# Second phase of a hybrid encoder layer: z, skip and gated row with tokens on partitions, sums of squares by ScalarE's accumulator

## What was changed

z is projected with tokens on partitions: the token tile is the stationary operand, the z weight moves, a block is 128 tokens by 512 channels. Both forms have 128 rows by 512 columns; the last z group, of 256 tokens, is 4 blocks of 512 columns in place of 8 of 256, so the z blocks of the second phase end at tile 29. The skip's four diagonal matmuls go into the inner product's accumulation. VectorE adds the carried part and then multiplies by `silz` in SBUF, the gated row is turned by four matmuls against the identity, and the turned row is copied out of PSUM by VectorE for the first half and by ScalarE for the second. The Gram matmuls and `diag` are gone: ScalarE squares the row of 1024 and accumulates. The diff, cut:

```diff
--- before.py
+++ after.py
@@ -696,8 +696,8 @@
                     else:
                         pe.wait_ge(silz_ready, zb - 1)
                     for kk in range(8):
-                        ins = nc.tensor.matmul(R2[:, zb % 2 * 512:zb % 2 * 512 + 512], lhsT=Wz[:, kk, zb * 128:(zb + 1) * 128], rhs=xT[1][:, kk, :],
-                                               start=(kk == 0), stop=(kk == 7))
+                        ins = nc.tensor.matmul(R2[:, zb % 2 * 512:zb % 2 * 512 + 512], lhsT=xT[1][:, kk, zb // 2 * 128:zb // 2 * 128 + 128],
+                                               rhs=Wz[:, kk, zb % 2 * 512:zb % 2 * 512 + 512], start=(kk == 0), stop=(kk == 7))
                     z_full.inc(ins)
 
                 for h in range(8):
@@ -886,11 +886,9 @@
                         for zb in ZS[h]:
                             act.wait_ge(z_full, zb + 1)
                             act.wait_ge(mix_full, 64)
-                            silz_ready.inc(nc.scalar.activation(out=silz0[:, zb, :], in_=R2[:, zb % 2 * 512:zb % 2 * 512 + 512], func=AF.Silu))
+                            silz_ready.inc(nc.scalar.activation(out=xh1[:, zb // 2, zb % 2 * 512:zb % 2 * 512 + 512], in_=R2[:, zb % 2 * 512:zb % 2 * 512 + 512], func=AF.Silu))
             conv_out(106)
             conv_out(107)
-
-        silz0 = xh1[:].rearrange("p i n -> p (i n)").rearrange("p (k t) -> p k t", t=512)
 
         def fill_of(s, v):
             return ring[RING.index((s, v)) % 4]
@@ -1391,7 +1389,7 @@
 
         Wo = sb("Wo", (128, 16, D), BF16)
         aT = [sb("aT%d" % i, (128, 8, 256), BF16) for i in range(2)]
-        silz = [b[:].rearrange("p i n -> p (i n)").rearrange("p (k t) -> p k t", t=512) for b in (xh1, HN)]
+        silz = [xh1[:], HN[:]]
         diagD = sb("diagD", (128, 8, 128), BF16)
         Mt = [sb("Mt%d" % i, (128, 2048), BF16) for i in range(2)]
         CBm = [sb("CBm%d" % i, (128, 2, 128), BF16) for i in range(2)]
@@ -1401,7 +1399,7 @@
         hSb = [sb("hSb%d" % i, (128, D), BF16) for i in range(NS)]
         cdj = sb("cdj", (128, NS, 8), F32)
         ye = [sb("ye%d" % i, (128, 512), F32) for i in range(2)]
-        yb = [sb("yb%d" % i, (128, 512), BF16) for i in range(2)]
+        yb = [sb("yb%d" % i, (128, D), BF16) for i in range(2)]
         bT = [sb("bT%d" % i, (128, 8, 128), BF16) for i in range(2)]
         XR = [sb("XR%d" % i, (128, D), F32) for i in range(3)]
 
...
@@ -1487,11 +1483,12 @@
             pe.wait_ge(ug_ready, 72)
 
             def z_block(m, zb, B, read, b):
-                T, (xb, n) = ntok(m), z_buffer(m)
+                xb, n = z_buffer(m)
                 pe.wait_ge(ld_xT[xb], n)
                 pe.wait_ge(*read[b])
                 for k in range(8):
-                    ins = nc.tensor.matmul(B[b][:, 0:T], lhsT=Wz[:, k, zb * 128:(zb + 1) * 128], rhs=xT[xb][:, k, 0:T], start=(k == 0), stop=(k == 7))
+                    ins = nc.tensor.matmul(B[b], lhsT=xT[xb][:, k, zb // 2 * 128:zb // 2 * 128 + 128], rhs=Wz[:, k, zb % 2 * 512:zb % 2 * 512 + 512],
+                                           start=(k == 0), stop=(k == 7))
                 z_full.inc(ins)
                 read[b] = (silz_ready, 8 * m + zb + 1)
 
@@ -1520,11 +1517,16 @@
 
                 f, r = t // 2, t % 2
                 pe.wait_ge(*read_Y[0])
+                pe.wait_ge(diag_set, g + 1)
+                for q in range(4):
+                    k = 4 * g + q
+                    nc.tensor.matmul(R2[:, q * 128:(q + 1) * 128], lhsT=xbc[f % 2][:, k, 128 * r:128 * r + 128], rhs=diagD[:, k, :], start=(q == 0),
+                                     stop=False, skip_group_check=True)
                 pe.wait_ge(M_ready, 2 * t + g + 1)
                 for q in range(8):
                     hd_ = 8 * g + q
                     ins = nc.tensor.matmul(R2[:, q * 64:(q + 1) * 64], lhsT=Mt[t % 2][:, hd_ * 128:(hd_ + 1) * 128],
-                                           rhs=xtok[f % 2][:, r, hd_ * 64:(hd_ + 1) * 64], start=True, stop=True)
+                                           rhs=xtok[f % 2][:, r, hd_ * 64:(hd_ + 1) * 64], start=False, stop=(q == 7), skip_group_check=True)
                 yd_full.inc(ins)
                 pe.wait_ge(*read_Y[1])
                 for n, tq in states(t):
@@ -1540,19 +1542,12 @@
 
             def turn(t, g):
 
-                f, r = t // 2, t % 2
-                tk = slice(128 * r, 128 * r + 128)
-                pe.wait_ge(diag_set, g + 1)
-                pe.wait_ge(ydd_ready, 2 * t + g + 1)
+                pe.wait_ge(row_ready, 2 * t + g + 1)
                 for q in range(4):
-                    k = 4 * g + q
-                    nc.tensor.matmul(R2[:, q * 128:(q + 1) * 128], lhsT=diagD[:, k, :], rhs=xbc[f % 2][:, k, tk], start=(q == 0), stop=False,
-                                     skip_group_check=True)
-                for q in range(4):
-                    ins = nc.tensor.matmul(R2[:, q * 128:(q + 1) * 128], lhsT=yb[g][:, q * 128:(q + 1) * 128], rhs=identB[:], start=False, stop=(q == 3),
-                                           skip_group_check=True)
+                    c = 512 * g + q * 128
+                    ins = nc.tensor.matmul(R2[:, q * 128:(q + 1) * 128], lhsT=yb[t % 2][:, c:c + 128], rhs=identB[:], start=True, stop=True)
                 yT_full.inc(ins)
-                read_Y[0] = (b_ready, 2 * t + g + 1)
+                read_Y[0] = (bA_ready, t + 1) if g == 0 else (bB_ready, t + 1)
 
             def state(t):
                 f, r = t // 2, t % 2
@@ -1576,14 +1571,6 @@
                     st_full.inc(ins)
                     read_P[g] = (h_done, h_add(n, g))
 
-            def gram(t, b):
-                pe.wait_ge(b_ready, 2 * t + 2)
-                pe.wait_ge(*read_Q[b])
-                for k in range(8):
-                    ins = nc.tensor.matmul(Q[b][:, 0:128], lhsT=bT[t % 2][:, k, :], rhs=bT[t % 2][:, k, :], start=(k == 0), stop=(k == 7))
-                gram_full.inc(ins)
-                read_Q[b] = (diag_ready, t + 1)
-
             def out_a(t, c):
                 f, r = t // 2, t % 2
                 pe.wait_ge(ld_wo[0], 32)
@@ -1597,6 +1584,8 @@
 
             def out_b(t, c):
                 pe.wait_ge(ld_wo[1], 32)
+                pe.wait_ge(bA_ready, t + 1)
+                pe.wait_ge(bB_ready, t + 1)
                 pe.wait_ge(*read_O[c])
                 for k in range(8):
                     ins = nc.tensor.matmul(O[c], lhsT=bT[t % 2][:, k, :], rhs=Wo[:, 8 + k, c * 512:(c + 1) * 512], start=(k == 0), stop=(k == 7))
@@ -1636,7 +1625,7 @@
                     decay(t + 1, 3, 0)
                 if t < 34:
                     turn(t, 0)
-                if t < 32 and t != 3:
+                if t < 30 and t != 3:
                     m, zb = (1, 2 * t + 2) if t < 3 else (t // 4 + 1, 2 * (t % 4))
                     z_block(m, zb, P, read_P, 0)
                     z_block(m, zb + 1, P, read_P, 1)
@@ -1644,7 +1633,6 @@
                     inner(t, 1)
                 if t >= 1:
                     out_a(t - 1, 1)
-                    gram(t - 1, 1)
                 if t < 32:
                     state(t)
                 elif t < 34:
@@ -1664,10 +1652,10 @@
 
         def act_scan():
             def silu_z(m, zb, B):
-                T = ntok(m)
                 act.wait_ge(z_full, 8 * m + zb + 1)
-                act.wait_ge(b_ready, max(0, 8 * (m - 1)))
-                silz_ready.inc(nc.scalar.activation(out=silz[m % 2][:, zb, 0:T], in_=B[:, (zb % 2) * 512:(zb % 2) * 512 + T], func=AF.Silu))
+                act.wait_ge(row_ready, max(0, 8 * (m - 1)))
+                silz_ready.inc(nc.scalar.activation(out=silz[m % 2][:, zb // 2, zb % 2 * 512:zb % 2 * 512 + 512],
+                                                    in_=B[:, (zb % 2) * 512:(zb % 2) * 512 + 512], func=AF.Silu))
 
             def lexp(t, g):
                 b = (g + 1) % 2
@@ -1684,10 +1672,16 @@
 
             def rstd2(t):
                 src, dst, ready = sg2[t % 2], rs2[t % 2], rs2_ready
-                act.wait_ge(diag_ready, t + 1)
+                act.wait_ge(row_ready, 2 * t + 2)
                 act.wait_ge(xb_ready, max(0, 2 * (t - 1)))
+                act.wait_ge(act_own, act_own.inc(nc.scalar.activation(out=junkB[:], in_=yb[t % 2][:], func=AF.Square, accum_out=src)))
                 act.wait_ge(act_own, act_own.inc(nc.scalar.activation(out=dst, in_=src, func=AF.Ln, scale=1.0 / 1024, bias=epsc)))
                 ready.inc(nc.scalar.activation(out=dst, in_=dst, func=AF.Exp, scale=-0.5))
+
+            def b_half1(t):
+                act.wait_ge(yT_full, 2 * t + 2)
+                act.wait_ge(b_full, max(0, 2 * (t - 1)))
+                bB_ready.inc(nc.scalar.copy(out=bT[t % 2][:, 4:8, :], in_=v3(R2[:, 0:512], 128)))
 
             def final(t):
                 act.wait_ge(xb_ready, 2 * t + 2)
...
@@ -1732,6 +1726,8 @@
                     rstd2(t - 1)
                 if t + 1 < 32:
                     state_copy(t + 1)
+                if t < 34:
```

(40 more changed lines are left out.)

## The program it belongs to

```python
y, h_last = ssd_scan(xs, dt, a, bm, cm, h0, chunk)
y = (y + xs * d_skip[:, None]).reshape(bsz, seqlen, D_B)      # D_B = 1024, skip per head of 64 channels
y = rms_norm(y * jax.nn.silu(z), norm_w)                       # mean square over the 1024 channels
y = x + jnp.concatenate([a_out, b_out], axis=-1) @ w_out       # b_out is that y
```

## The kernel as it stood

| | |
|---|---|
| time, median of 3 runs | 1143.58 us |
| the profiled execution | 1142.43 us |
| its span, slowest core | 1141.1 us (all cores 1126.8 to 1141.1) |
| TensorE busy | 1077.9 us, 94% |
| VectorE busy | 938.6 us, 82% |
| ScalarE busy | 678.2 us, 59% |
| GpSimd busy | 372.2 us, 33% |

### Profiler output for the unedited kernel

How to read it: one execution, slowest core, us unless ns; L and a number is a source line. 1 busy time by engine, 2 the same in 40 slices (tenths; PEclk the granted TensorE clock), 3 DMA queues, 4 the chain that set the end, 5 groups by cost and what they waited for, 6 DMA issues and landing times.

```text
span 1141.1 us, 22748 instructions; the slowest of 8 cores (1126.8 to 1141.1 us)
## 1 busy us (share of the span) xinstructions
PE 1077.9 (94%) x6744; PEld 556.0 (49%) x6744; DVE 938.6 (82%) x1382; ACT 678.2 (59%) x1200; POOL 372.2 (33%) x321
## 2 busy tenths in 40 slices
PE   5998899999999999999999679999999999999986
PEld 4443444444444444444456334555555555555553
DVE  3588888988888898968898648888888888889886
ACT  5675748475574846546565445666666666666642
POOL 4513424233242333424435322222222222222350
PEclk9999999999999999999999879999999999999999
DMA  7999873545454453534782875656566777666754
GB/s 222 247 159 185 218 209 106 175 135 139 159 141 159 124 168 111 150 97 106 181 190 95 211 214 133 205 145 199 161 183 153 201 182 200 161 168 176 176 186 130
DMA packets 215894, 190.03 MB, mean 167 GB/s; under 512 B 87745, under 2 KB 190189, under 8 KB 213566
## 3 DMA queue, kind: packets, MB, share of 16 engines
q1 hardware_dynamic: 198766, 171.80, 54.2%
q0 software_dynamic: 17008, 16.78, 9.5%
HBM read 114.78 MB, written 70.41 MB: 162 GB/s over the span
## 4 chain that ended last, share of the span: by engine, by line
PE 80%; DVE 6%; ACT 4%; issue 4%; DMA 3%; SPq 1%; DVEq 0%; ACTq 0%; POOL 0%; POOLq 0%
PE R L687 28%; PE MO L1602 10%; PE MO L1593 10%; PE R L1494 8%; PE R L648 5%; PE R L649 5%; DVE acc L1035 3%; PE R L1515 2%; DMA XF<-rd 1%; PE R L1526 1%; PE R L1549 1%; PE R L1536 1%; PE R L1552 1%; PE R L1583 1%; PE MO L721 1%
## 5 line engine op out<-in xcount | busy, mean ns | idle before, releaser
L1035 DVE SCALAR_TENSOR_TENSOR acc<-raw,cst,acc 128x512 f32<-128x512 bf16 (+1 forms) x324 | 300.0, 928 | 47.3 <-ACT raw L843 19.1
L1156 POOL TENSOR_TENSOR aTr<-mx,ug 128x512 bf16<-128x512 f32 (+1 forms) x72 | 90.0, 1249 | 336.6 <-DVE mx L1064 302.2
L687 PE MATMUL R<-xT,Wx 128*128 128x512 bf16 (+1 forms) x864 | 192.5, 368 | 4.8 <-ACT raw L843 3.1
L1865 POOL TENSOR_TENSOR hTf<-hTf,cdp 128x1024 f32<-128x1024 f32 x31 | 59.0, 1903 | 320.1 <-ACT hTb L1683 320.1
L835 ACT ACTIVATE acc<-R,cst 128x512 f32<-128x512 f32 (+1 forms) x108 | 81.2, 752 | 110.8 <-PE R L687 109.6
L687 PE MATMUL R<-xT,Wg 128*128 128x512 bf16 (+1 forms) x576 | 130.7, 370 | 4.9 <-DVE VagA L944 4.1
L1593 PE MATMUL MO<-Wo,aT 128*128 128x512 bf16 x544 | 131.5, 386 | 0.7 <-DVE XR L1781 0.7
L687 PE MATMUL R<-xT,Wu 128*128 128x512 bf16 (+1 forms) x576 | 129.2, 367 | 0.0
L1602 PE MATMUL MO<-Wo,bT 128*128 128x512 bf16 x544 | 126.8, 379 | 0.0
L687 PEld LDWEIGHTS R<-xT,Wx 128*128 128x128 bf16 x864 | 79.6, 98 | 81.4 <-issue 5.9
L1676 ACT ACTIVATE Mt<-R 128x512 bf16<-128x512 f32 x136 | 77.0, 596 | 61.1 <-PE R L1515 60.8
(11 more groups left out here) (249 smaller groups left out, 1913.7 us busy)
## 6 DMA issues: line engine op xcount, KB each, us to landing
XF<-xp SPq DMA_DIRECT2D x32, 512.0 KB, 5.1
XR<-xp SPq DMA_DIRECT2D x32, 512.0 KB, 4.6
yp<-XR SPq DMA_DIRECT2D x32, 512.0 KB, 5.3
actd<-actb SPq DMA_DIRECT2D x96, 128.0 KB, 2.5
aT<-atd SPq DMA_DIRECT2D x17, 512.0 KB, 5.9
atd<-aTr SPq DMA_DIRECT2D x64, 128.0 KB, 3.5
xtd<-xT SPq DMA_DIRECT2D x8, 1024.0 KB, 7.6
xT<-xtd SPq DMA_DIRECT2D x8, 1024.0 KB, 6.6
```

Of the source, the lines that this page charges most:

```text
L687: ins = nc.tensor.matmul(P[:, 0:T], lhsT=W[:, kk, c * 128:(c + 1) * 128], rhs=X[:, kk, 0:T], start=(kk == 0), stop=(kk == 7))
L1035: ins = nc.vector.scalar_tensor_tensor(out=A, in0=src, scalar=cwb[:, p, k:k + 1], in1=A, op0=ALU.mult, op1=ALU.add)
L1156: aT_ready.inc(nc.gpsimd.tensor_tensor(out=aTr[h % 4][:, 0:T], in0=mx[:, h % 2, 0:T], in1=ug[h % 2][:, 0:T], op=ALU.mult))
L1865: hdec_ready.inc(nc.gpsimd.tensor_tensor(out=H, in0=H, in1=cd, op=ALU.mult))
```

## A guess before measuring

The prediction took TensorE to bound the second phase: -0.45 us of Gram and +0.40 of turn waits, near 0 to -0.45, taken as -0.15 us over 34 tiles, 1143.6 - 5 = 1138.6, say 1139 us, range 1127 to 1151.

## Measured

Change in run time: +1.1%.

| | before | changed |
|---|---|---|
| time, median | 1143.56 us | 1157.66 us (1155.6 to 1158.44) |
| ratio to before, 95% interval | | 1.0113, 1.0097 to 1.0129 |
| span of the slowest core | 1141.1 us | 1154.6 us |
| TensorE busy | 1077.9 us | 1072.5 us |
| VectorE busy | 938.6 us | 902.3 us |

A forecast was written before the change was run, and what follows sets the result against it.

The forecast's parts named there:

- TensorE bounds the steady tile: Second phase, steady part: TensorE always busy, one token tile in 14.00 us; removing the Gram matmuls takes 0.45 us off each.
- VectorE and ScalarE have room for the moved work: Per tile, VectorE has about 1.6 us free and ScalarE about 5; ScalarE gets squares (about 1.3 us), either the copy (+0.6).
- the price of the turns' waits: Between inner product and turn, the added gate makes the first turn wait about 0.25 us and the second about 0.15.
- the first turn's 0.25 us: First turn of a tile: waits about 0.25 us because GpSimd's xdd multiply slows the gate.
- GpSimd in the gate's way: Gate on VectorE: GpSimd, making xdd, ends some 0.3 us after the gate wants to start; hidden-state copies come 1.2 us earlier.
- The prediction's other side: If GpSimd stays where it is, the gate ends about 853.1, each tile grows 0.6 us: 1164 us; slower had chance 0.06.
- 0.9 us of lateness: First turn, if GpSimd stays where it is: the gate ends about 853.1, 0.9 us late.
- Taking all 34 tiles alike: Second phase: the same -0.15 us taken for each of 34 tiles, 1143.6 - 5 = 1138.6 us.

## Looking back

### Why the prediction was wrong

The main cause of the measured loss: the gate, VectorE's multiply by `silz` (that is silu(z)), became a third dependent VectorE step between the inner product and the turn (the matmuls that transpose the row), and TensorE has too little other work there to cover it. Each steady tile lost about 0.70 us at its two turns and gained 0.45 us from the Gram matmuls, so it grew from 14.00 to 14.26 us. With the gating multiply left out the tile is 13.56 us and the kernel 1131.8 us, 0.987 of the time before the change; with the same work and both turns 1.7 us later in TensorE's order it is 13.61 us and 1135.3 us, 0.991. The change itself had 1.011.

That TensorE bounds the steady tile, so that the Gram's 0.45 us come off it: right. The kernel before, with seven of eight Gram matmuls taken out, went from 14.00 to 13.62 us a tile and its ratio to 0.9885.

That VectorE and ScalarE have room for the moved work: right in the steady tiles. With all of that work in place and only the turns later the tile is 13.61 us, and with ScalarE's squares cut from 1.06 to 0.21 us it stayed at 14.26.

The step that failed is the price of the turns' waits. The prediction gave the first turn 0.25 us and the second 0.15 us, 0.40 in all, a net of -0.05 us a tile, taken as -0.15. Measured were 0.30 and 0.41 us (moving the first turn alone gave back 0.29 us), a net of +0.26. For the second turn, from the end of the inner product: 0.10 us until VectorE starts, 0.69 + 0.17 + 0.69 + 0.17 + 0.42 us for the row (the gate was 0.42 us, not 0.35), 0.15 us from the end of the gate to the first turn matmul, and 0.16 us because four turn matmuls take 0.38 us after a stop and 0.22 in a stream. That is 2.55 us; `out_a` and `state` cover 2.16 us (1.73 + 0.43). For the first turn the prediction compared only when the row is ready with when TensorE is free, and left out the last two terms, the hand-over (0.15) and TensorE's restart (0.16), 0.31 us at each turn; for the second it shows no working. At the first turn the gate ended at 856.51 and TensorE's earlier work at 856.53, so by the prediction's comparison there was no wait at all, and 0.30 us were lost.

That the first turn's 0.25 us lie near the measured 0.30 is in good part luck. The prediction had them from GpSimd alone, and GpSimd's share of the 0.30 is 0.10; the other 0.20 us are the hand-over and the restart, less the little time by which the row would have been early.

The Trainium skill, "TensorE: Matmul & The Clock Gate", section "Step-by-step: what each phase is for", says that a stream of matmuls hides each one's drain and a single one pays for it; the traces agree in kind, with 0.38 us for the four after a stop against 0.22 us.

GpSimd in the gate's way: the mechanism was there, with little weight. GpSimd's multiply ended at 856.23, 0.24 us after the gate had started (the prediction had 0.3), and the gate took 0.52 us instead of 0.42: 0.10 us. The prediction's other side, in which GpSimd stays where it is and the kernel takes 1164 us, missed too: its time lies near the measured one, but GpSimd came 1.03 us earlier against the row, much as the prediction had estimated (1.2), and its share of the loss in a tile is 0.10 of 0.70 us. Its 0.9 us of lateness also doesn't fit its own times: a gate that ends at 853.1 is 1.1 us behind the turn's place at 852.00. What a longer overlap costs shows in two tiles between 713 and 743 us, where GpSimd's multiply ended 0.53 us after the gate had started: the gate took 0.81 us and each of them 14.55 us. The mask multiply that GpSimd held up before (2.07 us) runs free behind the gate (0.68 us), and that bought nothing, as it was not on the chain. The Trainium skill, "SBUF — State Buffer", section "Who interferes with whom", says that a VectorE instruction with two SBUF inputs contends with a GpSimd instruction that reads SBUF. By that rule the traces agree, on both multiplies (2.07 us against 0.68, 0.52 against 0.42).

Taking all 34 tiles alike: also wrong. At +0.26 us each they would come to 8.8 us, 1152.4 us in all. The 27 steady and near-steady tiles cost 7.9 us, the last five spacings 6.2 us more (67.9 to 74.1 us on core 1; 4.6 to 9.0 over the cores). Where there is little or no z work, the tile is bounded by the chain of copy, inner product, three VectorE steps and turn. There the Gram matmuls were worth nothing (12.90 us with seven of eight taken out), and the gate costs its full 0.59 us (the middle tile without z: 12.89 us before, 13.49 with the change, 12.90 without the gate). With the gate left out the last five took 69.2 us on core 1, so most of the 6.2 us is the gate's too. Three of them, with two whole z blocks in tiles 28 and 29 in place of half blocks in 28 to 31, were still 1.6 us longer than before (38.8 before, 40.4 without the gate). The granted clock has a part in it as well (below). Spreading the blocks again did not make the kernel faster, so how the end of the phase adds up stays open.

### What to carry to other kernels

When an operation moves in front of a hand-over to the engine that sets the pace, add up that one interval: all dependent steps, the gaps between them, the hand-over and the restart, against the work that the pacing engine has to cover it. Here 0.59 us more per hand-over, on an engine with room to spare, undid a real saving of 0.45 us per tile. Before giving up such a change, move the waiting operation later in the pacing engine's order: that alone turned +1.1% into -0.9% (VectorE's copy of the first half moved with it).

### What the runs showed of the hardware

- Data that arrives just as TensorE runs dry is already late: the gate ended 0.02 us before the matmuls ahead, and the turn still ended 0.30 us later than in a stream.
- A dependent VectorE instruction started 0.17 us after the end of the one it waited for, in every run (863.01 after 862.14 + 0.69); VectorE picked up TensorE's result 0.10 us after its recorded end (861.28 after 861.18).
- A bf16 multiply on VectorE that starts while GpSimd is in a multiply of its own grows by the overlap less about 0.14 us: 0.10 us for an overlap of 0.24, 0.39 for 0.53 (rows below), 0.46 for 0.60 (with both turns later, at no cost there) and 1.39 for 1.52 (the mask multiply of the kernel before).

```profile
725.68 1.90 POOL L1837 TENSOR_TENSOR xdd<-VS,wdec 128x1024 bf16<-128x1024 bf16 x1
```

```profile
727.05 0.81 DVE L1750 TENSOR_TENSOR yb<-yb,HN 128x512 bf16<-128x512 bf16 x1 [0.17 <-DVE yb L1747]
```

- At the end of the phase the granted clock fell. In the last tile but one of the changed kernel, on core 1, TensorE stood idle for 1.01 and then 1.62 us, with the granted clock at full level until 1121 us; from 1121 to 1123 us it was 0.57 in the mean, and the next eight matmuls of 512 columns took 3.55 us, against 1.90 us a little later, so for the most part at 1.2 GHz in place of 2.4. Timeline of TensorE:

```profile
1116.16 0.38 PE L1523 MATMUL R<-diagD,XF 128*128 128x128 bf16 x4 [1.01 <-DVE bT L1755]
...
1121.11 0.45 PE L1548 MATMUL R<-identB,yb 128*128 128x128 bf16 x4 [1.62 <-DVE yb L1750]
...
1121.36 3.55 PE L1591 MATMUL MO<-Wo,bT 128*128 128x512 bf16 x8
...
1125.39 1.90 PE L1591 MATMUL MO<-Wo,bT 128*128 128x512 bf16 x8
```

Core 3 had the same two stops in the same tile and kept its clock:

```profile
1118.12 0.38 PE L1548 MATMUL R<-identB,yb 128*128 128x128 bf16 x4 [1.62 <-DVE yb L1750]
1118.34 1.89 PE L1591 MATMUL MO<-Wo,bT 128*128 128x512 bf16 x8
```

Between 1060 and 1118 us the granted clock fell below full level at least once on all eight cores of the changed kernel, and on none of the kernel before. The longer stops are the likely reason, but no run shows it, and on core 3 such a stop alone did not bring the fall.
